# Value products moved to the head of TensorE's iteration, one iteration after the transposes

### What does this kernel compute?

```python
oa = banded_causal_attention(rope(qa), rope(ka), va, 127, sinks)   # 8 heads, 2 key heads, window of 128
ob = dilated_attention(rope(qb), rope(kb), vb)                     # 4 heads, pairs (128,1) (512,4) (2048,16)
oc = memory_attention(qc, mk, mv)                                  # 4 heads, 256 memory tokens
y = concatenate([rms_normalize(oa), rms_normalize(ob), rms_normalize(oc)])
y = y * g_branch * silu(z)
x = layer_norm(ALPHA * x + y @ w_out)
```

### What was edited?

TensorE's loop calls `times_v(v - 3)` at the head of the iteration, ahead of the scores, where it was at the end. As the unit number in the call is unchanged, the cyclic order of the parts stays what it was (value products, scores, transposes, filler), but the value products belong to a unit one younger: between the transposes of a unit and its value products lies the filler of one iteration, where the filler of two and another unit's scores and transposes lay. VectorE divides unit `v-3` in place of `v-4` at the head of its iteration. The table of when a branch is done moves by one iteration, which moves the normalisation of the last block's branches; a special case in `NORM_AT` goes.

```diff
 def branch_done(i, j):
-    return max(u for u, unit in enumerate(UNITS) if unit[0] == "abc"[j] and unit[1] == i) + 4
+    return max(u for u, unit in enumerate(UNITS) if unit[0] == "abc"[j] and unit[1] == i) + 3
...
-NORM_AT[NB - 2] = YSPLIT_AT[NB - 1, 2]
...
             for v in range(ITERATIONS):
+                if 0 <= v - 3 < n_units:
+                    times_v(v - 3)
                 if 0 <= v - 1 < n_units:
                     score(v - 1)
                 if 0 <= v - 2 < n_units:
                     transpose_probs(v - 2)
...
                 filler(v, 1)
-                if 0 <= v - 3 < n_units:
-                    times_v(v - 3)
...
             def branch_rms(i, j):
-                act.wait_ge(o_done, branch_done(i, j) - 3)
+                act.wait_ge(o_done, branch_done(i, j) - 2)
...
             for v in range(ITERATIONS):
-                if 0 <= v - 4 < n_units:
-                    unit_out(v - 4)
+                if 0 <= v - 3 < n_units:
+                    unit_out(v - 3)
                 if 0 <= v - 1 < n_units:
                     unit_max(v - 1)
                 if 0 <= v - 2 < n_units and two_tiles(v - 2):
                     unit_sides(v - 2)
```

### What does the profiler show before the change?

One profiled execution on the slowest core, in us unless ns is written; L12 is line 12 of the kernel. 1 busy time (PEld: TensorE's weight loads), 2 busy tenths in 40 slices (PEclk: granted clock), 3 DMA queues, 4 the chain that ended last, 5 costly groups with the idle time before them and its releaser, 6 DMA issues.

```text
span 505.4 us, 9699 instructions
## 1 busy us (share of the span) xinstructions
PE 489.3 (97%) x3480; PEld 448.2 (89%) x3480; DVE 310.9 (62%) x889; ACT 227.4 (45%) x512; POOL 72.7 (14%) x53
## 2 busy tenths in 40 slices
PE   4999999999999999999999999999999999999993
PEld 4999999999999988888888888899888888888882
DVE  4776645557574853434534468876767867787634
ACT  5633123112121134564545669946474655554640
POOL 0000000000000000111011100023232323231425
PEclk9999999999999999999999999999999999999998
DMA  8957272538633244432331357823342424241022
GB/s 284 377 160 205 89 245 83 172 122 266 210 110 112 95 138 134 133 94 90 95 95 49 97 173 238 247 58 105 110 137 63 149 56 151 64 145 45 3 81 83
DMA packets 51710, 67.82 MB, mean 134 GB/s; under 512 B 9553, under 2 KB 41297, under 8 KB 51665
## 3 DMA queue, kind: packets, MB, share of 16 engines
q1 hardware_dynamic: 51088, 66.17, 41.6%
q10 hardware_dynamic: 576, 1.05, 0.6%
HBM read 51.18 MB, written 16.02 MB: 133 GB/s over the span
## 4 chain that ended last, share of the span: by engine, by line
PE 90%; DMA 3%; DVE 3%; SPq 1%; ACT 1%; issue 1%; POOLq 0%; POOL 0%; ACTq 0%; DVEq 0%
PE long_ps L954 16%; PE o_ps L913 10%; PE wide L777 8%; PE wide L776 8%; PE wide L778 8%; PE long_ps L853 5%; PE long_ps L855 5%; PE wide L881 5%; PE narrow L893 5%; PE long_ps L854 5%; PE wide L882 4%; DMA q_pair<-q_spill 2%; PE wide L788 1%; PE wide L787 1%; PE wide L789 1%; PE narrow L931 1%
## 5 line engine op out<-in xcount | busy, mean ns | idle before, releaser
L776 PE MATMUL wide<-x_hi,w_hi 128*128 128x256 f32 x320 | 89.5, 280 | 0.3 <-DVE w_lo L1188 0.3
L777 PE MATMUL wide<-x_lo,w_hi 128*128 128x256 f32 x320 | 89.7, 280 | 0.0
L778 PE MATMUL wide<-x_hi,w_lo 128*128 128x256 f32 x320 | 89.4, 279 | 0.0
L776 PEld LDWEIGHTS wide<-x_hi,w_hi 128*128 128x128 f32 x320 | 60.2, 188 | 0.5 <-issue 0.4
L777 PEld LDWEIGHTS wide<-x_lo,w_hi 128*128 128x128 f32 x320 | 60.1, 188 | 0.0
L778 PEld LDWEIGHTS wide<-x_hi,w_lo 128*128 128x128 f32 x320 | 59.9, 187 | 0.0
L1035 ACT ACTIVATE spill<-turn 128x512 fp32r<-128x512 f32 x21 | 13.3, 632 | 103.3 <-DVE turn L1270 76.6
L1517 POOL TENSOR_TENSOR g_lo<-g_raw,g_hi 128x1024 fp32r<-128x1024 f32 x6 | 14.3, 2388 | 272.7 <-ACT g_hi L1040 272.7
L954 PE MATMUL long_ps<-wo_hi,y_hi 128*128 128x512 f32 x128 | 53.1, 415 | 0.0
L954 PE MATMUL long_ps<-wo_lo,y_hi 128*128 128x512 f32 x128 | 52.3, 408 | 0.0
L954 PE MATMUL long_ps<-wo_hi,y_lo 128*128 128x512 f32 x128 | 51.8, 404 | 0.0
(11 more groups left out here) (158 smaller groups left out, 1227.2 us busy)
## 6 DMA issues: line engine op xcount, KB each, us to landing
q_spill<-spill SPq DMA_DIRECT2D x32, 256.0 KB, 2.5
q_pair<-q_spill SPq DMA_DIRECT2D x128, 64.0 KB, 2.0
w_raw<-in_w_qkv SPq DMA_DIRECT2D x12, 512.0 KB, 5.3
x_raw<-in_x_t SPq DMA_DIRECT2D x16, 256.0 KB, 8.0
g_raw<-in_w_gate SPq DMA_DIRECT2D x8, 512.0 KB, 3.5
q_pair<-q_spill SPq DMA_DIRECT2D x32, 128.0 KB, 2.8
q_pair<-q_spill SPq DMA_DIRECT2D x128, 32.0 KB, 1.8
wo_raw<-in_w_out SPq DMA_DIRECT2D x8, 512.0 KB, 4.4
```

The source lines that it names most:

```text
L776: pe.matmul(dst, w_hi[s][:, k, f], t_hi[:, k, cols], start=(k == 0), stop=False)
L777: pe.matmul(dst, w_hi[s][:, k, f], t_lo[:, k, cols], start=False, stop=False)
L778: mm = pe.matmul(dst, w_lo[s][:, k, f], t_hi[:, k, cols], start=False, stop=(k == KT - 1))
```

### How fast was the old version?

| | before |
|---|---|
| median of three runs | 507.02 us |
| profiled execution, its own time | 507.9 us |
| its span in the profile | 505.4 us |
| TensorE busy (matmul) | 489.3 us, 97% |
| TensorE weight loads | 448.2 us, 89% |
| VectorE busy | 310.9 us, 62% |
| ScalarE busy | 227.4 us, 45% |
| GpSimd busy | 72.7 us, 14% |
| TensorE share of the chain that ended last | 90% |

### What did the forecast say?

TensorE was taken to bound the kernel where the change acts. Waits in blocks 4 to 7, 1.05 + 2.1 + 3.0 + 5.4 = 11.5 us, plus perhaps 1 us for late copies, gave 519 us, range 512 to 525.

### Did it help?

Change in run time: +2.7%.

The kernel after took 520.76 us (median of four runs, 520.13 to 521.8) against 506.99 us before: a ratio of 1.0271, 95% interval 1.0255 to 1.0287. The two profiled executions differ by 12.5 us, in their own time (520.42 against 507.9) as in their span (517.9 against 505.4); the medians differ by 13.8 us.

What follows compares the result with a forecast made beforehand.

Steps and rivals of the forecast that it cites:

- The main cause: Value products of an a unit followed by a b unit would wait about 1.0 us (block 6) for VectorE's copy into prob_t.
- TensorE bounds the kernel: In the attention stretches TensorE is busy 49.64 of 50 and 30.00 of 30 us, with no idle time to win waits back.
- the earlier last unit saves nothing at the end: At the end TensorE runs the last output products without a gap; these set the end, so an earlier last unit shortens nothing.
- Block 6: Three pairs of an a unit followed by a b unit, estimated at 1.0 us each: 3.0 us.
- Block 5: Three pairs of an a unit followed by a b unit, estimated at 0.7 us each: 2.1 us.
- Block 4: Three pairs of an a unit followed by a b unit, estimated at 0.35 us each: 1.05 us.
- block 7: Four pairs of an a unit followed by a b unit, about 1.6 us for three and 0.6 for one: 5.4 us.
- The 1 us for late copies while the output weights are prepared: Late copies during the preparation of the output weights add perhaps 1 us more to the block terms.
- The way named to the other side: VectorE's copies come in time, only small gaps close: about 506.5 us; chances: faster by over 0.3% 0.03, within 0.3% 0.07.

### Why was the prediction right, and where its terms were off?

The prediction was 519 us, slower, with 512 to 525; the kernel took 520.76.

The main cause is the one named: the value products of an `a` unit (two heads of the sliding window) wait for VectorE's copy of its transposed probabilities, which stands in VectorE's queue behind the division of the unit before and the whole row maximum of the `b` unit that follows (one head of the dilated branch). With one iteration's filler between transposes and value products in place of two, that copy comes too late. In the trace after, TensorE's matmuls are idle 9.4 us for this copy in 12 places, and its weight loads 16.2 us in 16, where before there was no such wait. With ScalarE making the copy (without its mask), in the new order and with VectorE as busy as it was, the time fell from 520.8 to 512.2 us, and these waits were gone; most of the loss that is left goes with ScalarE's copies, late in turn, for which the matmuls were idle 3.2 us. With the merge of the far keys left out of VectorE's queue it fell to 510.9 us.

That TensorE bounds the kernel and can't win the waits back held: its work was unchanged, and of the 12.5 us by which the span grew 9.1 are idle time of its matmuls in the attention part and 3.4 are matmuls that took longer there. That the earlier last unit saves nothing at the end held too: after the last output product both kernels take the same 9.4 us, and that product ended 12.53 us later.

The prediction priced the waits by block of 128 tokens and by pairs, a pair being an `a` unit followed by a `b` unit. Block 6 was put at 1.0 us for each of three pairs, 3.0 us; it lost 3.2 us, a smaller fourth wait behind a memory unit among it. Block 5 was put at 2.1 and lost 2.5. Three terms were mis-sized. Block 4 was put at 1.05 us and lost 2.0. Its weight loads were idle 0.52, 0.75 and 1.15 us in the three pairs, and 0.43 us more for a copy by ScalarE, for which the prediction had no term there. Ahead of the longest, at 364 us, VectorE adds the residual and takes its statistics (0.69 and 0.69 us) and starts the division at 365.68, 0.8 us after the value products, where it started 0.1 us after them in the pair before; the estimate was scaled from an iteration without such work ahead of the division. The same estimate put block 7 at 5.4 us, and it lost 4.6. The 1 us for late copies while the output weights are prepared was a net 0.24 us. These errors cancel, so it is partly luck that the terms add up to the 12.5 us by which the profile grew; the medians differ by 13.8 us.

The way named to the other side, that the copies come in time as the division leaves the queue earlier, didn't happen: the division starts from the value products as before, so nothing in the queue moves forward.

One thing the prediction did not see: the copy is not alone at the limit. With the copy put ahead of the row maximum in the queue the kernel still took 519.6 us, and TensorE waited 7.1 us for the exponentials of the `b` units in place of 9.4 us for the copies. In block 6 of that kernel division, copy, maximum, merge and exponential take 4.7 us from the end of the value products, and TensorE could have used the exponential after about 4.1 us. So this other order of VectorE's queue only moved the wait.

### What carries over to other kernels?

Taking an iteration out of a software pipeline's lag costs nothing in work and can still cost time: add up, from the traces, the in-order queue of each engine that stands between producer and consumer, other units' work in that queue included, and compare it with what the consumer has left to do. Do it for the iteration with the longest queue (here a late block, a `b` unit after an `a` unit), with what the previous iteration leaves behind. The Trainium skill advises, under "Perfetto Trace Analysis", section "Optimization Strategy", to find the gaps on the engine that one optimizes and the instruction whose semaphore ends them. The trace bears it out: here the idle column of the value products named the copy at once, while VectorE's 60% busy gave no hint of it.

### What did the runs show of the hardware that was not expected?

TensorE's two idle times bracket what a late operand costs. In the kernel with the value products moved forward, the weight loads sat idle 16.2 us for VectorE's late copies, the matmuls 9.4 us, and the span grew by 12.5 us. A weight load's gap begins while the last matmul still runs (1.05 against 0.61 us in one place), and after a gap the eight value products take 1.11 us in the chain where they take 0.84 us without one, which is counted as busy. Over the attention part, from 190 us on, busy matmul time rose by 3.4 us with no more work, and idle matmul time by 9.1 us. Twelve gaps at 0.27 us would be 3.2 us, an estimate from these rows, so the idle time and the longer products together account for the loss. The granted clock was 1.00 from 340 to 490 us, where all 9.4 us of the matmuls' idle time for the copies lie.
